# Token rows and results of eight experts through tables in DRAM, with indexed transfers, in one decoder step

**Profiler page.** How to read it: one execution, slowest core, us unless ns; L and a number is a source line. 1 busy time by engine, 2 the same in 40 slices (tenths; PEclk the granted TensorE clock), 3 DMA queues, 4 the chain that set the end, 5 groups by cost and what they waited for, 6 DMA issues and landing times.

```text
span 1907.8 us, 25481 instructions
## 1 busy us (share of the span) xinstructions
PE 1825.3 (96%) x10385; PEld 1516.8 (80%) x10385; DVE 1461.5 (77%) x1809; ACT 1101.1 (58%) x1100; POOL 12.2 (1%) x26
## 2 busy tenths in 40 slices
PE   5998999999999989999999999999999999999996
PEld 2996677999989967767888878878888788788884
DVE  2867858554457768688888888888888888888996
ACT  3855334333327643347766776766767767667674
POOL 0000000000000000000000000000000000000000
PEclk7999989999999999899999999999999999999998
DMA  9446436643467462177999998998998989999991
GB/s 378 168 140 221 156 138 221 243 153 99 147 202 267 156 205 86 51 288 290 344 358 340 339 360 328 352 351 333 358 344 334 365 325 352 350 337 356 344 359 57
DMA packets 92698, 505.33 MB, mean 265 GB/s; under 512 B 8128, under 2 KB 8544, under 8 KB 41248
## 3 DMA queue, kind: packets, MB, share of 16 engines
q1 hardware_dynamic: 90336, 489.60, 69.7%
q0 software_dynamic: 2240, 14.03, 1.9%
HBM read 494.88 MB, written 8.72 MB: 264 GB/s over the span
## 4 chain that ended last, share of the span: by engine, by line
PE 74%; DVE 17%; ACT 4%; issue 2%; DMA 1%; SPq 1%; DVEq 0%; ACTq 0%
PE bank L655 71%; DVE wlo L465 5%; ACT whi L459 1%; DVE work L1856 1%; PE bank L1188 1%; ACT L1345 1%; ACT work L1345 1%; DMA raw<-in_ada 1%; DMA raw<-in_w_in 1%; SPq L588 1%; DVE hT L1761 1%; PE bank L910 1%; DVE y_low L2319 1%; DVE work L1857 1%; DVE work L2193 0%
## 5 line engine op out<-in xcount | busy, mean ns | idle before, releaser
L465 DVE TENSOR_TENSOR wlo<-raw,whi 128x2048 fp32r<-128x2048 f32 (+1 forms) x412 | 921.3, 2261 | 178.3 <-ACT whi L459 177.1
L459 ACT ACTIVATE whi<-raw 128x2048 fp32r<-128x2048 f32 (+1 forms) x412 | 761.1, 1889 | 81.8 <-PE bank L655 73.6
L655 PE MATMUL bank<-whi,hg_high 128*128 128x512 f32 x896 | 361.2, 403 | 1.5 <-DVE hg_low L2304 1.5
L655 PE MATMUL bank<-wlo,hg_high 128*128 128x512 f32 x896 | 355.0, 396 | 0.0
L655 PE MATMUL bank<-whi,hg_low 128*128 128x512 f32 x896 | 355.0, 396 | 0.0
L655 PE MATMUL bank<-hh,whi 128*128 128x320 f32 x944 | 300.1, 318 | 15.5 <-DVE hl L1787 4.8
L655 PE MATMUL bank<-hh,wlo 128*128 128x320 f32 x944 | 295.2, 313 | 0.0
L655 PE MATMUL bank<-hl,whi 128*128 128x320 f32 x944 | 294.8, 312 | 0.0
L1345 ACT ACTIVATE work<-bank 128x512 f32<-128x512 f32 (+5 forms) x195 | 89.6, 480 | 206.1 <-PE bank L655 186.6
L655 PEld LDWEIGHTS bank<-hh,whi 128*128 128x128 f32 x944 | 180.3, 191 | 35.6 <-issue 24.9
L655 PEld LDWEIGHTS bank<-whi,hg_low 128*128 128x128 f32 x896 | 168.7, 188 | 40.9
(11 more groups left out here) (279 smaller groups left out, 1833.6 us busy)
## 6 DMA issues: line engine op xcount, KB each, us to landing
raw<-in_moe SPq DMA_DIRECT2D x336, 1024.0 KB, 4.8
raw<-in_ada SPq DMA_DIRECT2D x56, 1024.0 KB, 5.3
raw<-in_w_in SPq DMA_DIRECT2D x30, 1024.0 KB, 6.1
raw<-in_gu SPq DMA_DIRECT2D x22, 1024.0 KB, 4.9
raw<-in_down SPq DMA_DIRECT2D x16, 704.0 KB, 4.0
raw<-in_w_out SPq DMA_DIRECT2D x8, 1024.0 KB, 4.9
work<-in_s_gdn POOLq DMA_DIRECT2D x2, 2048.0 KB, 13.0
out_gdn_s<-work POOLq DMA_DIRECT2D x2, 2048.0 KB, 10.2
```

The lines of the kernel that those rows point to most:

```text
L459: ac.activation(whi[:, part(n), 0:width(n)], raw[:, slot, 0:width(n)], ACT.Copy).then_inc(S("w_high"), 1)
L465: ve.tensor_tensor(wlo[:, slot, 0:width(n)], raw[:, slot, 0:width(n)], whi[:, part(n), 0:width(n)], ALU.subtract).then_inc(S("w_low"), 1)
L655: return pe.matmul(out, lhsT, rhs, start=start, stop=stop, **k)
```

**Starting point.**

| what | value |
|---|---|
| time, median of 3 runs (lowest to highest) | 1908.32 us (1908.12 to 1911.16) |
| the profiled execution's own time | its span, 1907.8 us |
| TensorE matmuls busy (PE) | 1825.3 us, 96% |
| VectorE busy (DVE) | 1461.5 us, 77% |
| ScalarE busy (ACT) | 1101.1 us, 58% |
| GpSimd busy (POOL) | 12.2 us, 1% |
| chain of waits that ended last | PE 74%, DVE 17%, ACT 4% |
| DMA | 505.33 MB, mean 265 GB/s |

**Reference program.**

```python
def moe(h, w_router, w_gate, w_up, w_down):          # h: tokens x 1024
    logits = (h @ w_router).astype(jnp.float32)      # 8 experts
    top_v, top_i = lax.top_k(logits, TOP_K)          # TOP_K = 2
    top_w = jax.nn.softmax(top_v, axis=-1)
    combine = jnp.sum(jax.nn.one_hot(top_i, N_EXPERTS) * top_w[..., None], axis=-2)
    y = jnp.zeros_like(h)
    for e in range(N_EXPERTS):                       # w_gate[e]: 1024 x 3584
        y = y + combine[..., e:e + 1] * swiglu(h, w_gate[e], w_up[e], w_down[e])
    return y
```

**Change tried.** Before the first expert, GpSimd writes every token's row of 1024 numbers twice, once for each of its experts, into a table in DRAM (`x_rows`, 128 rows for each expert in the first pass) by six indexed transfers. Expert 0 still gets its tokens through TensorE, now by 24 matmuls that gather and turn them at once. For experts 1 to 7 GpSimd reads a block of 128 rows back, and only the 8 transposes are left. The results of experts 0 to 6 are copied by ScalarE to `YE` and stored in a second table (`y_rows`). During expert 7, six indexed transfers fetch two result rows for each token, VectorE weighs and adds them (`join`), and 24 transposes turn the sum, which is added to the residual. Expert 7 itself is scattered by TensorE at the end, as before. The first block of each expert in the table of tokens is cleared with zeros during layer 0. The second pass is changed likewise.

```diff
+            def take_rows(rows):
+                for c in range(2):
+                    for i, (_, nt) in enumerate(TILES):
+                        po.indirect_dma_start(
+                            (HT[0:nt, i, :], TAKEN[i][0:nt, :])[c], None, rows[:, :],
+                            bass.IndirectOffsetOnAxis(ap=taken_at[0:nt, 3 * c + i:3 * c + i + 1], axis=0)).then_inc(S("rows_moved"), 16)
+            po.wait_ge(S("routed"), 2)
+            po.wait_ge(S("htok"), 6)
+            po.wait_ge(S("rows_clear"), 16 * (NE + 1))
+            for c in range(2):
+                for i, (_, nt) in enumerate(TILES):
+                    po.indirect_dma_start(
+                        XROWS[:, :], bass.IndirectOffsetOnAxis(ap=row_at[0:nt, 3 * c + i:3 * c + i + 1], axis=0),
+                        HT[0:nt, i, :], None).then_inc(S("rows_moved"), 16)
+            po.wait_ge(S("rows_moved"), 6 * 16)
+            for e in range(1, NE + 1):
+                if e < NE:
+                    if e > 1:
+                        po.wait_ge(S("e_xt_mm"), 2 * e)
+                    po.dma_start(XE, expert_rows(XROWS, e * MAXPASS)).then_inc(S("e_tok"), 16)
+                if e > 1:
+                    po.wait_ge(S("e_yhigh"), 2 * e - 2)
+                    po.dma_start(expert_rows(YROWS, e - 2), YE).then_inc(S("e_out"), 16)
+            po.wait_ge(S("routed"), 3)
+            po.wait_ge(S("e_xt_mm"), 2 * NE)
+            po.wait_ge(S("e_out"), 16 * (NE - 1))
+            take_rows(YROWS)
...
+            def gather_first(c, bank):
+                for i, (_, nt) in enumerate(TILES):
+                    for k in range(4):
+                        f = slice((4 * c + k) * P, (4 * c + k + 1) * P)
+                        ins = mm(bank[:, k * P:(k + 1) * P], HT[0:nt, i, f], ONEH[0:nt, i, :], i == 0 and k == 0, i == 2,
+                                 skip_group_check=True)
+                return ins
...
             def beside(e, c, kind, b):                       # TensorE
-                if e and c in (1, 2) and (kind, b) in SPREAD:
-                    j = 4 * (c - 1) + SPREAD.index((kind, b))
+                if e == NE - 1 and c in (3, 4) and (kind, b) in SPREAD:
+                    j = 4 * (c - 3) + SPREAD.index((kind, b))
                     if j == 0:
-                        pe.wait_ge(S("e_ylow"), 2 * e)
+                        pe.wait_ge(S("joined"), 3)
                     else:
-                        pe.wait_ge(S("e_scatter"), KD * (e - 1) + j)
-                    scatter(j, B[5]).then_inc(S("e_sc_mm"), 1)
-                if e < NE - 1 and c in (3, 4) and (kind, b) in ((UP, 0), (DOWN, 0)):
+                        pe.wait_ge(S("e_scatter"), j)
+                    turn_taken(j, B[5]).then_inc(S("e_sc_mm"), 1)
+                if e < NE - 1 and c == 4 and (kind, b) in ((UP, 0), (DOWN, 0)):
                     h = kind // 2
-                    if c == 3:
-                        pe.wait_ge(S("onehot"), e + 2)
...
-                        gather(e + 1, h, B[5]).then_inc(S("e_gather_mm"), 1)
-                    else:
-                        pe.wait_ge(S("e_tok"), 2 * e + 4)
-                        if h:
-                            pe.wait_ge(S("e_in"), 2 * e + 3)
-                        turn_gathered(h, B[5]).then_inc(S("e_xt_mm"), 1)
-                if c == 5 and (kind, b) == (UP, 0):
-                    pe.wait_ge(S("onew"), e + 1)
...
+                    pe.wait_ge(S("e_tok"), 16 * (e + 1))
+                    if h:
+                        pe.wait_ge(S("e_in"), 2 * e + 3)
+                    turn_gathered(h, B[5]).then_inc(S("e_xt_mm"), 1)
+                if e == NE - 1 and c == 5 and (kind, b) == (UP, 0):
...
                     turn_weights(B[5]).then_inc(S("e_wT_mm"), 1)
...
             def beside(e, c, kind, b):                       # VectorE; JOIN_AT = [(2, UP, 1), (2, DOWN, 0), (2, DOWN, 1)]
+                if e == NE - 1 and (c, kind, b) in JOIN_AT:
+                    i = JOIN_AT.index((c, kind, b))
+                    if i == 0:
+                        ve.wait_ge(S("rows_moved"), 2 * 6 * 16)
+                    join(i)
...
+            def join(i):
+                nt = TILES[i][1]
+                do(ts(HT[0:nt, i, :], HT[0:nt, i, :], SHARE[0:nt, i:i + 1], None, ALU.mult))
+                do(stt(HT[0:nt, i, :], TAKEN[i][0:nt, :], SHARE[0:nt, 3 + i:4 + i], HT[0:nt, i, :], ALU.mult, ALU.add), "joined")
```

More of the change, by code:

```diff
@@ L63 @@
 TD = KD * T
-FAR = 4096.0
+ROWS = MAXPASS * CAP
+NO_ROW = (NE - 1) * CAP
+NO_MORE = NE * (ROWS - CAP)
 TILES = [(0, P), (P, P), (TP, TS)]
@@ L91 @@
 SPREAD = [(UP, 0), (UP, 1), (DOWN, 0), (DOWN, 1)]
+JOIN_AT = [(2, UP, 1), (2, DOWN, 0), (2, DOWN, 1)]
 R_SLOTS, R_PARTS = 7, 3
@@ L163 @@
 CF = {}
-N_CF = _pack(CF, [("ident", P), ("ones", P), ("tri", P), ("tri_s", TS), ("strict", P), ("seq", NSEQ), ("block", TS), ("seq4", NSEQ // 2), ("eps", 1)])
+N_CF = _pack(CF, [("ident", P), ("ones", P), ("tri", P), ("tri_s", TS), ("strict", P), ("seq", NSEQ), ("block", TS), ("seq4", NSEQ // 2), ("eps", 1),
+                  ("first_row", NE), ("limit", NE), ("first_taken", NE), ("first_more", NE)])
 CB = {}
@@ L189, in shape_constants @@
     put(f, CF, "seq4", np.arange(TS)[:, None] // LSEQ % 4 == np.arange(4)[None, :])
+    put(f, CF, "first_row", np.tile(np.arange(NE) * ROWS, (P, 1)))
+    put(f, CF, "limit", np.tile(np.where(np.arange(NE) < NE - 1, CAP, 0), (P, 1)))
+    put(f, CF, "first_taken", np.tile(np.arange(NE) * CAP - NO_ROW, (P, 1)))
+    put(f, CF, "first_more", np.tile(np.arange(NE) * (ROWS - CAP) - CAP - NO_MORE, (P, 1)))
     put(b, CB, "level", np.concatenate(
@@ L253, in build @@
         LG = gAB
-        lgE, sel, cw = (sb(n, [P, 3 * NE]) for n in ("lg_e", "sel", "cw"))
-        rank = cw
-        pos, cwp = (sb(n, [P, 3 * (NE + 1)]) for n in ("pos", "cwp"))
+        lgE, sel, cw, rank, pos, row = (sb(n, [P, 3 * NE]) for n in ("lg_e", "sel", "cw", "rank", "pos", "row"))
+        row_at, taken_at = (sb(n, [P, 6], I32) for n in ("row_at", "taken_at"))
         mx = sb("mx", [P, 3])
@@ L383, in build @@
         CBF = w(KD * P, N_CB)
-        HTH, HTL, ONEH = (v3(t[:, :], 3) for t in (hth_, htl_, oneh_))
+        HT = v3(w(0, 3 * D), 3)
         HGH, HGL = (t[:, :].rearrange("p (e k t) -> p e k t", e=2, k=KD) for t in (hgh_, hgl_))
@@ L388, in build, with expert_rows @@
         YEH, YEL, ONET = yeh_[:, :], yel_[:, :], onet_[:, :]
[L389 to L393, removed]
+        at = 3 * D + 4 * D + 4 * CH
+        YE = w(at, D)
+        at += 2 * D + T
+        ONEH, ONEW = v3(take(3 * P), 3), v3(take(3 * P), 3)
         EA = v3(take(2 * CH), 2)
+        XE = take(D)
+        assert at <= WORK + TD - CH
+        TAKEN = [take(D), take(D), XE]
+        SHARE = take(6)
         assert at <= WORK + TD
+        CMP, CEQ = (TAKEN[0][:, 3 * NE * NE * i:3 * NE * NE * (i + 1)].rearrange("p (a b) -> p a b", b=NE) for i in range(2))
+        BYC, FOUND, HELD, KEPT = (TAKEN[1][:, 64 * i:64 * i + n] for i, n in enumerate((6 * NE, 6, 3 * NE, 3 * NE)))
+        XROWS = nc.dram_tensor("x_rows", (NE * ROWS, D), F32, kind="Internal").ap()
+        YROWS = nc.dram_tensor("y_rows", (NO_ROW + 1, D), F32, kind="Internal").ap()
+        YMORE = nc.dram_tensor("y_more", (NO_MORE + 1, D), F32, kind="Internal").ap()
+        clear = w(0, D)
+        def expert_rows(rows, a):
+            return rows[0:rows.shape[0] // CAP * CAP, :].rearrange("(a b) d -> a b d", b=CAP)[a, :, :]
         GAB, GOB = (XB[2], XB[0]), (XB[1], XB[2])
@@ L598, in _ @@
             with sp.If(more > 0):
+                sp.wait_ge(S("e_scatter"), 2 * KD)
+                sp.dma_start(YMORE[NO_MORE:NO_MORE + 1, :], YROWS[NO_ROW:NO_ROW + 1, :]).then_inc(S("e_out_again"), 16)
                 with sp.Fori(1, MAXPASS) as r:
@@ L601, in _ @@
                         x = (r - 1) * NE + e
+                        sp.wait_ge(S("e_xt_mm"), x + 2 * NE)
+                        sp.dma_start(XE, expert_rows(XROWS, e * MAXPASS + r)).then_inc(S("e_tok_again"), 16)
                         for j in range(PER_E):
@@ L605, in _ @@
                               .then_inc(landed[j % R_SLOTS], 16)
+                        sp.wait_ge(S("e_yhigh"), x * 2 + (2 * NE + 2))
+                        sp.dma_start(expert_rows(YMORE, e * (MAXPASS - 1) + (r - 1)), YE).then_inc(S("e_out_again"), 16)
             sp.wait_ge(S("hs_norm"), 10)
@@ L630, in _ @@
                 po.dma_start(SC, A["s_conv"][l, :, :, :, :]).then_inc(S("conv_in"), 16)
+                if l == 0:
+                    after(po, "proj_mm", 0, 1)
+                    po.wait_ge(S("vec_own"), 1)
+                    for e in range(NE):
+                        po.dma_start(expert_rows(XROWS, e * MAXPASS), clear).then_inc(S("rows_clear"), 16)
+                    po.dma_start(YROWS[NO_ROW:NO_ROW + 1, :], clear[0:1, :]).then_inc(S("rows_clear"), 16)
                 after(po, "conv_done", l, 1)
@@ L647, in _ @@
                 store(O["gdn_s"][l, :, :, :, :], DS, "gdn_state_out")
```

(177 more changed lines are left out.)

66 lines of the change are left out of this document (22 added, 44 removed).

**Effect.** Change in run time: -1.4%.

The changed kernel takes 1880.45 us (median of 4 runs, 1877.41 to 1886.98), the kernel before, run beside it, 1908.22 us. The ratio is 0.9861, with a 95% interval of 0.9847 to 0.9875.

A forecast was written before the change was run, and what follows sets the result against it. TensorE was taken to set the expert stage's pace, with the DMA engines nearly the limit after the change. 35 us gained, less 2 for transposes and 5 for DMA, gave 28 us off: 1880 us, range 1867 to 1900.

The forecast's parts named there:

- 35 us off for seven gathers and seven scatters: Expert stage, TensorE: gather, scatter and weight transposes leaving its order save about 5.0 us an expert, 35 us for seven.
- 5 us lost because the DMA engines would be nearly full: Expert stage: row blocks raise demand to 370 GB/s against 384 shown at the start, so 5 us comes off the gain.
- The strongest way to the other side: Expert stage: row traffic holds weights to 345 GB/s, 13 MB more takes 36 us, about 1915 us; chance of slower 0.09.
- The first gather taken as even: Ahead of expert 0: copies and a step through SBUF go, 24 gathering matmuls are plain fp32; no net change.
- 2 us for 24 transposes: Last expert, TensorE: it gains 24 transposes, costing some 2 us by estimate.
- a fetch that "should just fit": Expert 7: fetching 2.6 MB of results behind the weights finishes before VectorE's join, 28 us after expert 6's last matmuls.

**Why the prediction was right, and where errors cancelled.**

The prediction was 1880 us, and 1880.45 came out. The main cause is the one it named: TensorE's order sets the pace of the expert stage, and gather, scatter and the turn of the weights left that order. The period of an expert went from 127.77 to 121.56 us with TensorE busy throughout. When the same number of columns was put back on TensorE alone, into a bank that nobody reads, the period returned to 126.80 us and the time to 1922.43 us, while VectorE and ScalarE kept their lighter load. The terms of the sum, one by one:

- **35 us off for seven gathers and seven scatters: the right mechanism, somewhat low.** It rested on 0.23 and 0.15 us from start to start and 5.0 us an expert. Columns put back cost 5.24 us, and the whole period fell by 6.21. Of the other 0.97 us some 0.6 is a wait that the forecast did not count: before, TensorE had to wait in each expert until VectorE had added one group of scatter matmuls to the tokens. The last 0.4 us, about 1 ns in each of some 500 matmuls, is not explained. Experts 0 to 6 together gained 38.0 us. The forecast counted seven scatters, and the seventh lay in expert 7, where it took 2.6 us; on the forecast's terms the gain was thus 40.6 us.
- **5 us lost because the DMA engines would be nearly full: not there.** TensorE needed 370 GB/s and got 372, at a DMA share of 0.97. With every block of rows moved twice the period stayed at 121.56 us at 380 GB/s. The strongest way to the other side, weights held to 345 GB/s, is refuted by the same number: 345 GB/s was what TensorE asked for, not what the engines could give. The Trainium skill, page "DMA: Bandwidth & Descriptors", section "Where 436 GB/s comes from", says that for transfers between HBM and SBUF a limit of about 358 GB/s per core binds, and in the section "Bandwidth" around it that its measured figures for a single core, its neighbour idle, are higher, up to 425 GB/s. By the first, the 45.1 MB of an expert would have taken 126 us (an estimate from that page) and the change would have been worth little; 372 and 380 GB/s in these traces agree with the second.
- **The first gather taken as even: 3.7 us lost.** The step that failed is that 24 plain fp32 matmuls would cost no more than ten and the way through SBUF; the forecast had no row for it. They are 48 in the trace and take 10.6 us, where gather, copies and transposes had taken 4.7. Two things add up. A wait of 2.86 us for the one-hot matrix (VectorE splits a weight chunk first) left the granted clock at 0.50 for most of the gather, which is some 4 us of the 10.6 by the spacing at either clock, an estimate; the rest goes with the two instructions for each matmul. All five profiles of the changed kernel and its variants have that wait, that clock and gathers of 10.2 to 10.6 us. Some 2 us more were lost behind it in expert 0, where TensorE waited 2.1 us for weight splits.
- **2 us for 24 transposes, and a fetch that "should just fit": 9.6 us lost in expert 7, or 12.2 with the scatter that left it.** The 24 transposes come in eight groups of three. Without a wait for a weight split behind the first group, they take 4.3 us from start to start, 0.18 us each, where the transposes of the gathered tokens, in groups of four, take 0.09. The fetch was priced by a plain transfer of 2 MB in 13 us; but the last result has to be stored first (5.2 us), and the six indexed transfers, issued one after another over 14 us beside the weights, were ready 27.8 us after the first. From expert 6's result to the join that made 34.9 us, where the forecast had allowed 28, and VectorE waited 3.3 us for the rows. Then the joins, which weigh and add the fetched rows, stand in VectorE's order, and TensorE waits 3.7 us for weight splits and 3.1 us for the residual step that must free the bank between two groups of transposes. With these three, 11.1 of the 12.2 us are counted. With the join one block later the stretch fell from 124.72 to 121.62 us: so 3.1 us are the join's moment, and the other 6.5 the transposes and the turns between TensorE and VectorE. With no fetch at all the second group of transposes came 4.15 us sooner, so the fetch's traffic costs little beside its lateness.

So the sum came out to half a microsecond, but not by its terms, and that closeness is luck. The matmuls that left were worth 5.6 us more than forecast, and the traffic beside the weights cost the steady experts nothing in place of 5; expert 7 lost 10.2 us more than forecast and the first gather 3.7; and 2.3 us were gained in the first 842 us, where five profiles with the same work ahead of the experts differ by 5.5 us.

**What to carry to other kernels.**

Where one engine has no gap, the time of a steady step is its own instructions, counted from start to start; work moved to an idle queue then is a full gain in that steady step, as long as the trace shows what rate the transfers reach where they are asked for more. Look at the first and the last turn of such a loop by themselves: there nothing runs ahead, and a chain of store, indexed fetch, join and transposes stands on the path even where its parts are small. Price a fetch as the whole chain from the producer's last store to the consumer, and place its consumer by that.

**What was not expected of the hardware.**

- TensorE's granted clock fell to 0.50 during a wait of 2.9 us ahead of the first gather, in the profiles of the changed kernel and of all four variants; before, it had fallen there after a wait of 1.45 us. In expert 7 a wait of 2.9 us was followed by a clock of 1.00 in the changed kernel and in two variants (rows moved twice, join later), and of 0.50 in the other two (columns put back, no fetch). The Trainium skill, page "TensorE: Matmul & The Clock Gate", section "What's actually happening", says that the clock follows how busy the array has lately been; these rows agree, but don't tell beforehand which wait is followed by a fall. From that wait to the result of expert 7 it took 73.3 us without the fetch, where the clock fell, and 70.9 in the changed kernel, where it did not.
- The transfers reached 372 GB/s at a share of 0.97 and 380 GB/s at 0.98, and a stretch of the changed kernel around the fetch even 418; the share alone, 0.93 at 345 GB/s before, told little of what was left.
- Issued beside the weights, one indexed transfer occupied GpSimd for 1.2 to 3.0 us in expert 7 and for 0.9 to 1.0 us at the first writes.
